# Foreign tokens of a retention layer: three quarters of a sequence in two directions, or half of it in one

### What is the reference?

```python
def step(s, inp):                                   # one chunk, per head; s is 128 x 256
    scores = einsum("bhid,bhjd->bhij", qi, ki) * decay_mask
    inner = einsum("bhij,bhje->bhie", scores, vi)
    cross = einsum("bhid,bhde->bhie", qi, s) * q_decay
    s_new = chunk_decay * s + einsum("bhjd,bhje->bhde", ki * k_decay, vi)
    return s_new, inner + cross
...
o_f, s_f = _retention_dir(q, k, v, log_gamma[0], s0[:, 0])
o_b, s_b = _retention_dir(flip(q, 1), flip(k, 1), flip(v, 1), log_gamma[1], s0[:, 1])
return o_f + flip(o_b, 1), stack([s_f, s_b], axis=1)
...
o = o * rsqrt(mean(o * o, axis=-1) + EPS)           # per head
ret_out = silu(g) * o
...
yc = conv3(xc.reshape(b, rows, 64, 1024), conv_w)   # samples; prompts: conv3(xc, conv_w)
```

### What does the change do?

A sample is now shared by two cores, half of it each, so four cores hold 512 sample tokens and one prompt, and the other four hold three prompts each. On the cores that own the first half, the host lays tokens, decay exponents, states, conv taps and the gMLP weights out in reversed order, so that the foreign half always comes first and only the forward state of 512 foreign tokens (4 tiles) is needed. Cores without a sample get zeros as foreign tokens and run the same program. The 768 own tokens are three blocks; blocks 0 and 1 are neighbours on the sample cores, and VectorE makes the state that block 1 starts from forward, and block 0 starts from backward, out of the final state of the other. All 12 pairs now leave final states, and the outputs of two blocks, not one, add the product of q with a state. A flag multiplies these q by zero on cores without a sample. All keys, not those of two blocks, are transposed. The order at the end of the retention, and the PSUM banks, change on all engines. The convolution pads each 64-token row; on prompt cores ScalarE copies the edges between rows.

```diff
+BLOCKS = ((1, 1, 0, 0, 2, 2), (0, 0, 1, 1, 2, 2))
+def pair(j):                       # order of outputs: (head, block)
+    return 2 * (j // 6) + j % 2, BLOCKS[0][j % 6]
+def state(f):                      # order of final states
+    return 2 * (f // 6) + f % 2, BLOCKS[1][f % 6]
...
 PE: turned(m)
-            for t in range(4):
-                inst = pe.transpose(PS[b][:, t * 128:(t + 1) * 128], kf[...], ident[:, :])
+            for jt in range(2):
+                for blk in range(3):
+                    inst = pe.transpose(PS[6 + jt][:, blk * 128:(blk + 1) * 128], kf[...], ident[:, :])
 PE: other_states(t)
-                pe.matmul(PS[4 + h][:, 0:256], kso[:, r, 0, h * 128:(h + 1) * 128], vo[:, r, h * 256:(h + 1) * 256], ...)
-                inst = pe.matmul(PS[4 + h][:, 256:512], kso[:, r, 1, h * 128:(h + 1) * 128], vo[...], ...)
+                inst = pe.matmul(PS[4 + h][:, 0:256], kso[:, r, h * 128:(h + 1) * 128], vo[...], ...)
...
-        for t in range(6):
+        for t in range(4):
             other_kv(t)
-            if t == 2:
-                other_stats(2, obank[("osum", 2)])
 PE: out_T(j)
-                if s == 2:
-                    terms += [(Sin_bf[:, 4 * d + h, ...], qdT[:, d, h, :]) for d in range(2)]
+                if blk == 0:
+                    terms += [(Sin_now[:, h, es], qdT[:, 0, h, qs]), (Sin_next[:, 4 + h, es], qdT[:, 1, h, qs])]
+                if blk == 1:
+                    terms += [(Sin_next[:, h, es], qdT[:, 0, h, qs]), (Sin_now[:, 4 + h, es], qdT[:, 1, h, qs])]
 PE: loop over i of the retention
             if i >= 3:
-                if i < 11:
-                    final_state(i - 3)
-                out_T(i - 3)
+                final_state(i - 3)
+            if i >= 5:
+                out_T(i - 5)
             scores(i)
-            if i >= 4:
-                out_stats(i - 4)
+            if i >= 6:
+                out_stats(i - 6)
 PE: behind the loop
-        g_unit(0, between=8)
-        out_T(9)
-        out_T(10)
-        g_unit(1, between=9)
-        out_stats(10)
-        out_T(11)
-        g_unit(2, between=11)
-        for m in range(3, 8):
+        final_state(9)
+        out_T(7)
+        g_unit(0, between=6)
+        final_state(10)
+        out_T(8)
+        final_state(11)
+        g_unit(1, between=7)
+        out_T(9)
+        g_unit(2, between=8)
+        out_T(10)
+        out_stats(9)
+        out_T(11)
+        g_unit(3, between=10)
+        out_stats(11)
+        for m in range(4, 8):
             g_unit(m)
 ACT: behind the loop (o_rms is Ln and Exp, g_out is Tanh)
-        for j in (9, 10, 11):
-            o_square(j)
-            o_rms(j - 1)
-        o_rms(11)
-        for m in range(8):
+        state_out(9)
+        o_square(7)
+        o_rms(6)
+        g_out(0)
+        state_out(10)
+        o_square(8)
+        state_out(11)
+        o_rms(7)
+        g_out(1)
+        o_square(9)
+        o_rms(8)
+        g_out(2)
+        o_square(10)
+        o_rms(9)
+        o_square(11)
+        o_rms(10)
+        g_out(3)
+        o_rms(11)
+        for m in range(4, 8):
             g_out(m)
 DVE: state handed from block to block
+        def Sin_next_out(f):
+            h, blk = state(f)
+            r = 4 * blk + h
+            dve.scalar_tensor_tensor(Sin_next[:, r, 0:256], SinF[:, r, :], g256[:, r:r + 1], Sfp[f % 3][:, blk, :], OP.mult, OP.add)
 banks of the gate units
-        gbank[key] = ((0, 1), (2, 4), (5, 3), (6, 7))[i % 4]
+    for m, banks in enumerate(((1, 4), (2, 0), (1, 4), (2, 0), (3, 4), (2, 0), (6, 7), (3, 4))):
+        gbank[("g", m)] = banks
 ACT: layer 1, per channel tile
+            act.activation(rows[:, :, 1:4, 0], rows[:, :, 0:3, 64], AF.Copy, scale=colsT[:, 9:10])
+            act.activation(rows[:, :, 0:3, 65], rows[:, :, 1:4, 1], AF.Copy, scale=colsT[:, 9:10])
```

More of the change, by code:

```diff
@@ L182, in _build @@
     gbB = sb("gbB", [128, 4, 128])
+    pos["at"] = at_nsq
+    sqR = sb("sqR", [128, 2, 2, 256], BF16)
     pos["at"] = at_tq
     zn = sb("zn", [128, 6, 512], BF16)
+    Sfp2 = sb("Sfp2", [128, 2, 256])
+    pos["at"] = at_tq
+    gtmp = sb("gtmp", [128, 2, NT])
     pos["at"] = at_tq
@@ L201, in _build @@
     gmT = sb("gmT", [128, 4, 2 * NT], BF16)
-    pos["at"] = at_k
+    pos["at"] = at_u + 6144
+    kf = sb("kf", [128, 2, NT])
+    pos["at"] = at_qk
+    onorm = sb("onorm", [128, 8, NT], BF16)
+    pos["at"] = at_qk
+    mixT = sb("mixT", [128, 8, NT], BF16)
+    pos["at"] = at_qd
     xr = sb("xr", [128, 8, NT])
     pos["at"] = zone
-    xo = sb("xo", [128, 3, 8, 256])
+    xo = sb("xo", [128, 2, 8, 256])
     triT = sb("triT", [128, 384])
@@ L222, in _build @@
     PT = sb("PT", [128, 6, 2, 256], BF16)
-    at_o = pos["at"]
-    onorm = sb("onorm", [128, 8, NT], BF16)
-    pos["at"] = at_o
-    zg = sb("zg", [128, 6, 512])
[L227 to L234, removed]
+    Sfp = [sb(f"Sfp{i}", [128, 2, 256]) for i in range(2)] + [Sfp2]
+    at_S = pos["at"]
+    SinF = sb("SinF", [128, 8, 256])
+    Sin_now = sb("Sin_now", [128, 8, 256], BF16)
+    pos["at"] = at_S
+    Sin_next = sb("Sin_next", [128, 8, 512], BF16)
+    pos["at"] = zone + 10240
+    zg = sb("zg", [128, 6, 512])
     pos["at"] = base
@@ L240, in _build @@
     cS = sb("cS", [128, 2, NT])
-    xc = sb("xc", [128, 2, NT], BF16)
+    xcA = sb("xcA", [128, 2, 8, 66], BF16)
+    xcB = sb("xcB", [128, 2, 1, 258], BF16)
+    xc = (xcA, xcB)
     tb = sb("tb", [128, 2, NT])
@@ L258, in _build @@
     ld = {n: Sig(nc, f"{n}_loaded", counts) for n in
-          ("ident", "vA", "vB", "tri", "qrow", "rde", "cols", "gws", "gb", "s0", "xo0", "xo1", "xo2") + tuple(f"x{k}" for k in range(8))}
+          ("ident", "vA", "vB", "tri", "qrow", "rde", "cols", "gws", "gb", "s0", "xo0", "xo1") + tuple(f"x{k}" for k in range(8))}
     st_ns = [Sig(nc, f"state{i}_stored", counts) for i in range(3)]
@@ L300, in sp_program @@
         sp.wait_ge(*piece_ready(("mod", 0, 0, 1)))
-        for b in range(3):
+        for b in range(2):
             sp.dma_start(out=xo[:, b, :, :], in_=xoth[b]).then_inc(*ld[f"xo{b}"].up(0, by=16))
@@ L306, in sp_program @@
         sp.dma_start(out=gbB[:, :, :], in_=gb_d[:, :, :]).then_inc(*ld["gb"].up(0, by=16))
-        for j in range(8):
-            sp.wait_ge(*ac.at("S_final", j))
-            sp.dma_start(out=ns_out[j // 4, :, j % 4].rearrange("d p e -> p d e"), in_=Sfp[:, j % 3, :, :]).then_inc(*st_ns[j % 3].up(j, by=16))
+        for f in range(12):
+            h, blk = state(f)
+            sp.wait_ge(*ac.at("S_final", f))
+            sp.dma_start(out=ns_out[blk, :, h].rearrange("d p e -> p d e"), in_=Sfp[f % 3][:, :, :]).then_inc(*st_ns[f % 3].up(f, by=16))
         for gi, (a, b_, c) in enumerate(GRPS):
@@ L314, in sp_program @@
         sp.wait_ge(*st_y.at(7, 1))
-        for j in (5, 6, 7):
+        for j in (9, 10, 11):
             sp.wait_ge(*st_ns[j % 3].at(j))
@@ L444, in pe_program @@
             readers[m] = [ac.at("qT", m)]
-            readers[4 + m // 2] = [ve.at("qdT", m)]
+            readers[4 + m // 2] = [ac.at("qTB", m)]
         def turned(m):
-            b = 6 + m % 2
-            claim(b)
+            for b in (6, 7):
+                claim(b)
             if m == 0:
@@ L465, in k_unit @@
         def k_unit(m):
-            b = 2 * (m % 3)
+            b = kbank[m]
             standing("k", ("k", m), m, b)
-            readers[b] = [ac.at("kf", m)]
-            readers[b + 1] = [ac.at("kTB", m)]
+            for i in range(2):
+                readers[b + i] = [ac.at("kf", m)]
         def u_unit(m):
@@ L540, in v_group, with v_waits @@
         def v_group(i):
-            t, hv = 2 * (i // 4) + i % 2, i // 2 % 2
+            t, hv = i % 6, i // 6
             b = vbank[("v", i)]
-            moving(f"v{hv}", ("v", t, hv), lambda k: hT[:, k, t * 128:(t + 1) * 128], b)
-            readers[b] = [ac.at("v", t) if hv == 0 else ac.at("v1", t) if t < 2 else ve.at("v", t)]
+            moving(f"v{hv}", ("v", i), lambda k: hT[:, k, t * 128:(t + 1) * 128], b)
+            readers[b] = [v_ready(i)]
+        def v_waits(h, blk):
+            if h % 2 == 0:
+                for jt in range(2):
+                    pe.wait_ge(*v_ready(6 * (h // 2) + 2 * blk + jt))
         def scores(j):
-            s, h = j // 4, j % 4
+            h, blk = pair(j)
             b = sbank(j)
@@ L578, in out_T, with final_state @@
             readers[b] = [ve.at("onorm", j)]
-        def final_state(j):
-            s, h = j // 4, j % 4
-            b = vbank[("St", j)]
+        def final_state(f):
+            h, blk = state(f)
+            b = vbank[("St", f)]
             claim(b)
+            if f == 0:
+                pe.wait_ge(*ve.at("ksc", 3))
+                pe.wait_ge(*ac.at("ksc", 3))
+            v_waits(h, blk)
             for d in range(2):
[L585 to L588, removed]
+                inst = group(PS[b][:, d * 256:(d + 1) * 256], [(ksc[:, 2 * blk + jt, d, h * 128:(h + 1) * 128],
```

(182 more changed lines are left out.)

199 lines of the change are left out of this document (92 added, 107 removed).

### What did one profiled run look like?

One profiled execution on the slowest core, in us unless ns is written; L12 is line 12 of the kernel. 1 busy time (PEld: TensorE's weight loads), 2 busy tenths in 40 slices (PEclk: granted clock), 3 DMA queues, 4 the chain that ended last, 5 costly groups with the idle time before them and its releaser, 6 DMA issues.

```text
span 668.9 us, 12348 instructions; the slowest of 8 cores (666.0 to 668.9 us)
## 1 busy us (share of the span) xinstructions
PE 631.6 (94%) x4255; PEld 376.7 (56%) x4255; DVE 372.8 (56%) x798; ACT 314.4 (47%) x557; POOL 44.3 (7%) x87
## 2 busy tenths in 40 slices
PE   0599999999999999999999999999999999999994
PEld 0255645556666656566565656666565656544584
DVE  0374544575484556666987114988857676312134
ACT  0846745557534478777121214333568777410011
POOL 1000000200011000000100000010000000000000
PEclk9989999999999999999999999999999999999998
DMA  8999997562689999895899999999974577540013
GB/s 226 159 170 204 228 209 126 90 132 83 123 126 167 170 169 171 146 166 104 124 165 170 170 170 169 163 158 173 168 141 84 107 117 138 105 83 1 1 56 134
DMA packets 17932, 93.03 MB, mean 139 GB/s; under 512 B 2384, under 2 KB 5840, under 8 KB 8144
## 3 DMA queue, kind: packets, MB, share of 16 engines
q0 software_dynamic: 11088, 78.78, 70.1%
q1 hardware_dynamic: 6784, 13.48, 6.4%
HBM read 165.78 MB, written 5.24 MB: 256 GB/s over the span
## 4 chain that ended last, share of the span: by engine, by line
PE 89%; ACT 3%; issue 2%; DVE 2%; DMA 2%; SPq 0%; DVEq 0%; POOL 0%; ACTq 0%
PE ps L682 53%; PE ps L359 18%; PE ps L864 12%; DMA vecBT<-vecB 2%; PE ps L416 2%; PE ps L439 1%; PE ps L377 1%; PE ps L435 1%; ACT sqo L978 1%; ACT nsq L900 0%; DVE xT L1593 0%; PE ps L376 0%; PE ps L523 0%; PE ps L521 0%; SPq L292 0%
## 5 line engine op out<-in xcount | busy, mean ns | idle before, releaser
L682 PE MATMUL ps<-hT,ring 128*128 128x512 bf16 (+1 forms) x1408 | 231.7, 326 | 0.7 <-DVE tq L1524 0.4
L682 PEld LDWEIGHTS ps<-hT,ring 128*128 128x128 bf16 x1408 | 137.4, 98 | 90.8 <-issue 1.2
L1524 DVE TENSOR_TENSOR tq<-ps,rstd 128x256 f32<-128x256 f32 (+1 forms) x160 | 87.0, 555 | 61.1 <-ACT aT L1148 36.6
L1145 ACT ACTIVATE rl<-tq,wbias 128x256 f32<-128x256 f32 (+1 forms) x128 | 76.3, 606 | 27.1 <-DVE tq L1524 24.9
L682 PE MATMUL ps<-aT,ring 128*128 128x512 bf16 (+1 forms) x512 | 84.2, 326 | 0.0
L864 PE MATMUL ps<-aT,ring 128*128 128x512 bf16 (+1 forms) x512 | 83.9, 326 | 0.0
L1229 DVE SCALAR_TENSOR_TENSOR prod<-ring,scB 128x1024 bf16<-128x1024 bf16 x64 | 76.1, 1218 | 0.0
L864 PEld LDWEIGHTS ps<-aT,ring 128*128 128x128 bf16 x512 | 50.1, 98 | 33.5
L682 PEld LDWEIGHTS ps<-aT,ring 128*128 128x128 bf16 x512 | 49.9, 98 | 32.3
L1133 ACT ACTIVATE hT<-xT,Amod 128x256 bf16<-128x256 f32 (+1 forms) x48 | 26.8, 605 | 87.9 <-DVE xT L1488 87.9
L1488 DVE SCALAR_TENSOR_TENSOR xT<-ps,mod,xT 128x256 f32<-128x256 f32 (+1 forms) x48 | 28.6, 614 | 53.4 <-PE ps L682 53.4
(11 more groups left out here) (141 smaller groups left out, 637.1 us busy)
## 6 DMA issues: line engine op xcount, KB each, us to landing
ring<-l_ffn_w POOLq DMA_DIRECT2D x32, 1024.0 KB, 15.1
ring<-l_w_mod POOLq DMA_DIRECT2D x24, 1024.0 KB, 16.7
ring<-l_w_in POOLq DMA_DIRECT2D x14, 1024.0 KB, 20.0
xT<-xin SPq DMA_DIRECT2D x4, 768.0 KB, 11.3
xo<-xoth SPq DMA_DIRECT2D x3, 1024.0 KB, 23.4
ring<-l_w_out POOLq DMA_DIRECT2D x4, 768.0 KB, 12.9
ns<-Sfp SPq DMA_DIRECT2D x8, 256.0 KB, 2.2
ring<-l_w_out POOLq DMA_DIRECT2D x2, 1024.0 KB, 15.1
```

Source lines behind the costliest of these rows:

```text
L682: inst = pe.matmul(PS[b][:, 0:width], w[:, k, m * 128:(m + 1) * 128], rhs(k), start=(first and k == ks[0]), stop=(last and k == ks[-1]))
L1145: act.activation(rl[:, m % 2, a:b_], tq[m % 3][:, a:b_], AF.Relu, bias=wbias[2 * l][:, m, c:c + 1]).then_inc(*ac.up("relu", l, m, gi))
L1524: dve.tensor_tensor(out[:, a:b_], PS[b][:, 0:b_ - a], rstd[:, a:b_], OP.mult).then_inc(*ve.up(*sig, gi))
```

### What were the times without the change?

| what | value |
|---|---|
| time, median of 3 runs | 670.3 us (669.77 to 670.92) |
| profiled execution: span of the slowest core | 668.9 us |
| spans of the 8 cores in it | 666.0 to 668.9 us |
| TensorE busy, whole span | 631.6 us (94%) |
| VectorE, ScalarE busy | 372.8 us (56%), 314.4 us (47%) |
| TensorE busy, 100 to 120 us / 160 to 180 us | 20.00 us / 18.78 us |
| ScalarE busy, 160 to 180 us | 11.27 us |
| share of the DMA engines, 100 to 110 us / 110 to 120 us | 1.03 / 0.23 |

### Faster or slower?

Slower: a run takes 0.58% more time than it did.

The changed kernel takes 674.4 us (median; 673.0 to 674.6) against 670.4 us: a ratio of 1.0058, 95% interval 1.0044 to 1.0072, so 4 us slower where 5 us faster was forecast. In some executions the cores of a die ran at a lower clock and the time was some per cent longer: the ratios leave these out, the medians in the tables do not. The changed kernel's profiled execution has a span of 671.9 us on core 3. TensorE's busy time fell from 631.6 to 627.6 us, and its mean granted clock on the slowest core from 0.990 to 0.984.

A forecast was written before the change was run, and what follows sets the result against it. TensorE was taken to bound the changed stage, 85 to 160 us; 670.3 us less 10.6 of its own work plus about 6 of waits at the end of the retention gave about 665.5 us, range 659 to 672.

The forecast's parts named there:

- TensorE's own work falls by 10.6 us: Stage from 85 to 160 us: 15.3 us of TensorE work removed less 4.7 us added, 10.6 us net.
- TensorE bounds the stage, and the removed work is worth 15.3 us: 85 to 160 us, TensorE almost gapless: foreign tiles save 10.7 us, foreign states 3.7, third block's sums 0.9.
- The added states and products cost 3.5 us, the transposes 1.2 us: TensorE additions: four final states 1.8 us, 16 state products in the outputs 1.7, eight more transposes 1.2.
- About 6 us of new waits, from eight more table loads and a bank hand-over: End of retention: eight more 1.28 us ScalarE loads and a shared PSUM bank add about 6 us of waits.
- The edge copies are small ScalarE work off the path: Convolution: ScalarE's copies of edges between rows are small and off the path; no time was charged.
- The strongest way to slower: End of retention: eight loads on the chain plus 3 us bank waits lose 13 us, giving 673; slower overall 0.18.

### Why was the prediction wrong: the give-back was more than twice its size?

The change made the kernel 4 us slower (ratio 1.0058) because ScalarE's table switches between the heads' Ln and the gates' Tanh, and the waits and lower clock that follow from them, cost 8.2 us: with Exp in the place of Tanh, so that no switch is needed there and every other instruction keeps its place, the kernel took 666.6 us, and from the first gate unit to the output projection 31.4 us instead of 39.9 (29.4 before the change). Small edge copies in layer 1, with ScalarE's longer wait ahead of them, cost 2.7 us more: without them it took 671.5 us, and without both 664.3 us, against 670.3 to 671.0 us for the kernel before. The costs are differences of the ratios to the kernel before, run beside each.

The forecast was 665.5 us (670.3 - 10.6 + 6 is 665.7): TensorE's own work falls by 10.6 us, and about 6 us come back as waits at the end of the retention.

- **TensorE bounds the stage, and the removed work is worth 15.3 us.** This held but for 0.6 us. From the first sum of the foreign tokens' squares to the first z unit the stretch shrank by 14.3 us, and four more products of the foreign states, 0.4 us, fell away behind it. The forecast had 3.7 us for the states; at 0.11 us from one product to the next they are 3.5.
- **The added states and products cost 3.5 us, the transposes 1.2 us.** The first held as far as the trace can tell: the stretch from the first z unit to the first gate unit grew by 0.9 us, some 1.3 us of work now stands behind that gate unit, and 0.4 us of foreign states and 0.8 us of waits left the same stretch, 3.4 us in all. The second did not: the stretch ahead of the foreign tokens grew by 4.1 us. Eight transposes are 0.9 us of TensorE's time, but since each head now uses two banks instead of one, TensorE waits twice 0.4 us and once 1.4 us for the copies out of them. Some 0.6 us of the growth stand ahead of the first transpose. This is read from the trace only; no run altered it.
- **About 6 us of new waits, from eight more table loads and a bank hand-over.** This is the step that failed, as a term of the sum that was mis-sized. The mechanism was right: nine loads of 1.28 us stand in the stretch, and the waits are those that were named, 2.7 us for the first gate unit's bank and 3.0 us for the Ln of the head before; they grew by 5.4 us (6.6 against 1.2). What was missing is the second price of a wait. Behind it the granted clock was 0.72 on average over 6 us and 0.57 over 8 us on the slowest core, worth an estimated 4.1 us. So the term of 6 us came to 9.5. With 1.3 us of moved work that is 10.8 us, and the stretch from the first gate unit to the output projection grew by 10.5 us. With only the final state that waited for the bank put ahead of the first gate unit, 2.3 us of waits went, the clock of the profiled core stayed at 1.00 there, and the kernel took 670.2 us, 4.9 us less. This overlaps with the 8.2 us: with Exp the wait for the bank fell too, from 2.7 to 1.8 us. What the two edits give together no run shows.
- **The edge copies are small ScalarE work off the path.** This was wrong too. They are 0.32 and 0.31 us per channel tile, but they wait for the whole product where the tap copies had waited for half of it, and the next tile's bias copy stands behind them. VectorE waits for that bias (eight waits where there had been four), and TensorE for VectorE: 1.6 us at the start of layer 1 where it had been 0.4, with a lower clock behind it on four of the eight cores.

The strongest way to slower had been named: all eight new loads on the chain of work that ends last and 3 us of waits for the bank, 13 us in all, which gave 673 us. The cause is the right one; that the time came within 1.4 us is in part luck. Six of the nine loads stand in that chain, TensorE's waits there grew by 5.4 us and not by 13, and the lower clock, the transposed keys and layer 1 made up the rest. ScalarE was not full either, with 23.3 of the 30 us from 160 to 190 us busy: there was room for the loads, but not where TensorE waited for what stood behind them.

The Trainium skill's page "ScalarE: Activation LUTs", under "Table sets: the hidden batching unit", says that Ln and Exp share one set of tables, that Tanh is in another with Exp, and that calls should be batched by set. The trace agrees: no load stands between a Ln and its Exp, one of 1283 ns at each change from Exp to Tanh or from Tanh to Ln. Under "What ACT_TABLE_LOAD costs" the Trainium skill's page counts about 2.7 us for a switch with a drain. Here the Exp of a head ended at 171.72 us, the load began at 171.73 and the Tanh at 173.03, so a switch cost 1.3 us, and the measurement decides.

### What carries over to other kernels?

When two functions of different table sets are interleaved to hide latency, count a load for every change, at its measured length (1.28 us here), and put it on the chain wherever another engine waits for that engine's next result. Price a wait of TensorE twice: the time itself, and the stretch behind it if the granted clock falls. Small work on an idle engine is free only if nothing that a critical engine waits for stands behind it in that engine's order.

### What did the runs show of the hardware?

Waits of the same size did not always bring TensorE's clock down, not even on the cores of one execution. With Exp in the place of Tanh, TensorE waited 1.8 to 1.9 us for the first gate unit's bank on every core, and the granted clock from 155 to 200 us was 1.00 on five cores and 0.96 on average on three. In the changed kernel the wait of 1.6 us in layer 1 stood on all eight cores; the clock from 400 to 440 us stayed at 1.00 on four of them and was 0.96 on average on the other four, with 0.50 from 422 to 424 us on core 1. What decides it these runs do not show.
